# Four slots for the normalised rows, and three squares and scalings ahead of the first hi and lo parts

## The diff under test

`xn` gets four slots instead of two, in space that was free. A tile's square now waits for the transposes of the tile four before it. The load of the gain `g_mix` is issued after the loads of the first two row tiles instead of after the first. In the list, the front of tile 2 moves ahead of the back of tile 0, the back of tile 1 ahead of the first split, and the front of tile 3 behind the back of tile 2. GpSimd's masking of the spatial weights is tied to another item, so that it still follows the root of tile 3.

```diff
+XN_SLOTS = 4
...
-    s = [("front", 0), ("front", 1), ("back", 0), ("front", 2), ("split", 0), ("back", 1),
-         ("front", 3), ("back", 2), ("split", 1), ("front", 4), ("back", 3), ("front", 5),
+    s = [("front", 0), ("front", 1), ("front", 2), ("back", 0), ("back", 1), ("split", 0),
+         ("back", 2), ("front", 3), ("split", 1), ("front", 4), ("back", 3), ("front", 5),
          ("block", 0, 0), ("back", 4), ("front", 6), ("block", 0, 1), ("back", 5), ("front", 7),
...
-        xn = work[:, 0:2048].rearrange("p (s c) -> p s c", s=2)
+        xn = work[:, 0:4096].rearrange("p (s c) -> p s c", s=XN_SLOTS)
...
             load_rows(0)
+            load_rows(1)
             sp.dma_start(gain[:, :], a["g_mix"][0].partition_broadcast(P)).then_inc(gain_landed, 16)
-            load_rows(1)
             load_rows(2)
...
-                if item == ("back", 2):
+                if item == ("split", 1):
                     pool.wait_ge(wsp_landed, 16)
                     pool.wait_ge(rstd_ready, 4)
...
-                src = xn[rows, i % 2, :] if r < ROWS else xn_ffn[rows, :]
+                src = xn[rows, i % XN_SLOTS, :] if r < ROWS else xn_ffn[rows, :]
...
-                if 2 <= r < ROWS:
-                    act.wait_ge(turned, r - 1)
+                if XN_SLOTS <= r < ROWS:
+                    act.wait_ge(turned, r - XN_SLOTS + 1)
```

More of the change, by code:

```diff
@@ L1402, in norm_front @@
                     act.wait_ge(cat_lo, ROWS)
-                if 2 <= r < ROWS:
-                    act.wait_ge(turned, r - 1)
+                if XN_SLOTS <= r < ROWS:
+                    act.wait_ge(turned, r - XN_SLOTS + 1)
                 if ROWS < r < 2 * ROWS:
                     act.wait_ge(turned, r)
-                dst = xn[rows, i % 2, :] if r < ROWS else xn_ffn[rows, :] if r < 2 * ROWS else squares(r)
+                dst = xn[rows, i % XN_SLOTS, :] if r < ROWS else xn_ffn[rows, :] if r < 2 * ROWS else squares(r)
                 nc.scalar.activation(dst, src, ACT.Square,
@@ L1762, in norm_front @@
                 dve.wait_ge(rstd_ready, r + 1)
-                dst = xn[rows, i % 2, :] if r < ROWS else xn_ffn[rows, :] if r < 2 * ROWS else src
+                dst = xn[rows, i % XN_SLOTS, :] if r < ROWS else xn_ffn[rows, :] if r < 2 * ROWS else src
                 nc.vector.scalar_tensor_tensor(out=dst, in0=src, scalar=rstd[rows, r:r + 1],
```

## The computation

```python
def rms_norm(x, g, eps=1e-6):
    xf = x.astype(jnp.float32)
    y = xf * lax.rsqrt(jnp.mean(xf * xf, axis=-1, keepdims=True) + eps)
    return (y * g.astype(jnp.float32)).astype(x.dtype)
...
hp = rms_norm(yp, g_mix[l])
q, k, v, u, g = project(hp, w_in[l])      # z = h @ w_in
...
yp = yp + jnp.concatenate([a, m], axis=-1) @ w_out[l]
...
yp = yp + swiglu(rms_norm(yp, g_ffn[l]), w_gate[l], w_up[l], w_down[l])
y_prompt = rms_norm(yp, g_final)
```

## Baseline

| | |
|---|---|
| time, median of 3 runs | 1074.29 us (1074.25 to 1074.33) |
| profiled execution | 1073.38 us, span 1071.6 us |
| TensorE matmul (PE) busy | 1021.3 us, 95% of the span |
| TensorE weight load (PEld) busy | 933.3 us, 87% |
| VectorE (DVE) busy | 624.4 us, 58% |
| ScalarE (ACT) busy | 390.9 us, 36% |
| GpSimd (POOL) busy | 384.9 us, 36% |

### Profiler output for the unedited kernel

One profiled execution on the slowest core, in us unless ns is written; L12 is line 12 of the kernel. 1 busy time (PEld: TensorE's weight loads), 2 busy tenths in 40 slices (PEclk: granted clock), 3 DMA queues, 4 the chain that ended last, 5 costly groups with the idle time before them and its releaser, 6 DMA issues.

```text
span 1071.6 us, 19541 instructions
## 1 busy us (share of the span) xinstructions
PE 1021.3 (95%) x7160; PEld 933.3 (87%) x7160; DVE 624.4 (58%) x943; ACT 390.9 (36%) x763; POOL 384.9 (36%) x445
## 2 busy tenths in 40 slices
PE   5999999999999699999999999999999399999996
PEld 4999998888887699999999999999999177877785
DVE  5376547665444767666766666676566434554524
ACT  5412244444232443333333333333335334324331
POOL 2010100000000448677676677586572100021045
PEclk9999999999999899999999999999999699999999
DMA  7311331102223335365364364454547968777714
GB/s 264 103 42 42 80 83 44 39 1 74 84 99 104 111 92 159 116 182 156 98 197 138 108 194 138 120 175 127 150 128 272 319 253 286 253 252 258 275 40 162
DMA packets 176258, 155.84 MB, mean 145 GB/s; under 512 B 22352, under 2 KB 143760, under 8 KB 176208
## 3 DMA queue, kind: packets, MB, share of 16 engines
q1 hardware_dynamic: 176208, 155.16, 45.7%
HBM read 114.17 MB, written 41.06 MB: 145 GB/s over the span
## 4 chain that ended last, share of the span: by engine, by line
PE 88%; DVE 4%; DMA 4%; POOL 1%; issue 1%; ACT 1%; SPq 0%; POOLq 0%; ACTq 0%; DVEq 0%
PE ps L1031 27%; PE ps L1032 27%; PE ps L1033 27%; PE ps L1068 1%; PE ps L1362 1%; DMA xd_in<-act_scratch 1%; PE ps L1203 1%; PE ps L1181 1%; DMA out_state_gmlp_v_sample<-work 1%; DMA y_acc_odd<-in_w_down 1%; PE ps L1165 1%; DMA act_scratch<-act_sums 1%; DVE work L1829 1%; DVE ln_st L1823 1%; DVE work L1840 0%
## 5 line engine op out<-in xcount | busy, mean ns | idle before, releaser
L1031 PE MATMUL ps<-x_forms,w_forms 128*128 128x256 f32 (+1 forms) x1232 | 353.4, 287 | 9.7 <-DVE w_forms L1744 7.6
L1032 PE MATMUL ps<-x_forms,w_forms 128*128 128x256 f32 (+1 forms) x1232 | 354.3, 288 | 0.0
L1033 PE MATMUL ps<-x_forms,w_forms 128*128 128x256 f32 (+1 forms) x1232 | 353.1, 287 | 0.0
L1031 PEld LDWEIGHTS ps<-x_forms,w_forms 128*128 128x128 f32 x1232 | 235.7, 191 | 10.3 <-DVE w_forms L1744 5.8
L1033 PEld LDWEIGHTS ps<-x_forms,w_forms 128*128 128x128 f32 x1232 | 235.5, 191 | 0.0
L1032 PEld LDWEIGHTS ps<-x_forms,w_forms 128*128 128x128 f32 x1232 | 235.1, 191 | 0.0
L1031 PE MATMUL ps<-w_dn,x_dn 128*128 128x512 f32 x308 | 121.6, 395 | 0.0
L1032 PE MATMUL ps<-w_dn,x_dn 128*128 128x512 f32 x308 | 120.1, 390 | 0.0
L1033 PE MATMUL ps<-w_dn,x_dn 128*128 128x512 f32 x308 | 119.9, 389 | 0.0
L1744 DVE TENSOR_TENSOR w_forms<-w_sums,w_forms 128x512 fp32r<-128x512 f32 x88 | 74.4, 846 | 67.1 <-ACT w_forms L1568 66.7
L1744 DVE TENSOR_TENSOR w_dn<-wd_in,w_dn 128x1024 fp32r<-128x1024 f32 (+1 forms) x42 | 50.4, 1201 | 98.1 <-ACT w_dn L1684 98.0
(11 more groups left out here) (234 smaller groups left out, 2070.8 us busy)
## 6 DMA issues: line engine op xcount, KB each, us to landing
xd_in<-act_scratch SPq DMA_DIRECT2D x35, 512.0 KB, 7.0
t_raw<-in_w_down SPq DMA_DIRECT2D x88, 128.0 KB, 2.6
act_scratch<-act_sums SPq DMA_DIRECT2D x22, 512.0 KB, 4.1
y_acc_odd<-in_w_down SPq DMA_DIRECT2D x22, 512.0 KB, 4.7
wd_in<-t_scratch SPq DMA_DIRECT2D x20, 512.0 KB, 7.2
wd_in<-in_w_down SPq DMA_DIRECT2D x15, 512.0 KB, 6.2
stage<-in_w_in SPq DMA_DIRECT2D x28, 256.0 KB, 3.4
w_stage_even<-in_w_gate SPq DMA_DIRECT2D x22, 256.0 KB, 3.3
```

What stands on the lines that cost most here:

```text
L1031: mm(out, wh, xh, start=first, stop=False, skip_group_check=onto)
L1032: mm(out, wh, xl, start=False, stop=False, skip_group_check=onto)
L1033: return mm(out, wl, xh, start=False, stop=last, skip_group_check=onto)
```

## A guess before measuring

TensorE was taken to bound the kernel after the head; a fourth turn 2.0 us late, slightly reduced in case faster matmuls start at the old time, gave 1076.1 us, range 1074.7 to 1077.4 us.

## On the chip

The kernel needs nearly the same time, 0.2% more.

The changed kernel takes 1077.04 us (median of 17 runs), the kernel before, measured beside it, 1075.03 us: ratio 1.002, 95% interval 1.0011 to 1.0028, so 1.2 to 3.0 us slower. A second comparison, made with the experiments, gave 1077.77 against 1074.87 us, ratio 1.0031, interval 1.0019 to 1.0044.

What follows compares the result with a forecast made beforehand.

Steps and rivals of the forecast that it cites:

- a late fourth row tile: Head, before the first projection block: fourth turn at about 20.4 us instead of 18.34 us, 2.0 us late.
- The chain behind the third turn: Head: hi part 0.9 us, square to scaling 2.2 us, scaling and start of the fourth turn 1.3 us, together 4.4 us.
- Where the third turn ends: Head, TensorE: third turn from 14.0 to 16.0 us, after the first lo part; breaking even needed an end near 13.9 us.
- The start of the sum: Head: the old fourth turn at 18.34 us, against which about 20.4 us was counted as 2.0 us late.
- The discount for the clock: TensorE after the head: if faster matmuls start at the old time, about half the 2.0 us returns, so a slightly lower forecast.
- That nothing later takes up the loss: After the head: TensorE busy all 20.00 us from 40 to 60 us, so a later head moves the end by nearly as much.
- The rival forecast: Head: two adjoining turns raise the clock early, later turns take half their 1.97 us, block on time or slightly earlier, 1073.8 us.

## Review

### Why the prediction was right

**The forecast.** It was 1076.1 us, 1.8 us above the 1074.29 us then on record for the kernel before. Measured were 1077.04 against 1075.03 us, 2.0 us slower, and 1077.77 against 1074.87 us, 2.9 us slower. The reason given, a late fourth row tile, is the one that the runs show. The 0.9 us between 1076.1 and 1077.04 us are mostly the kernel before, which itself measured 0.7 us higher than its first three runs. Part of the closeness is luck, as told below; and the ratios of 1.002 and 1.0031 lie so near 0.2% that the forecast's choice between within 0.2% (0.57) and slower by over 0.2% (0.40) was not tested.

**The main cause.** In these sections a tile's turn is its eight transposes on TensorE, the hi part the rounded copy on ScalarE behind them, the lo part the remainder on VectorE, and the old head the first 40 us as the kernel before runs them. The change makes the kernel 2.0 us slower because the fourth row tile, which must be turned before the first projection block, is squared only after the third tile's hi part. ScalarE works its list in order, so hi part, square, root and scaling now follow the third turn one after the other, and TensorE idles 4.46 us there instead of 1.80 us. The fourth turn starts at 20.19 us, against 17.74 to 18.34 us in five traces with the old head, and the first projection matmul at 21.81 against 19.36 to 19.96 us. With this move alone in the old kernel the idle time was 4.45 us and the kernel 2.8 us slower; with it alone undone in the changed kernel the fourth turn came back to 18.71 us and the loss was 1.4 us (0.1 to 2.4). What causes that rest, the gain's later load or the third tile's earlier front, was not separated; the third tile's earlier front was never run alone.

The Trainium skill, "PSUM — Partial Sum Buffer", section "Engine vs sequencer instructions", calls the queues of ScalarE, VectorE and GpSimd strict FIFO. The trace agrees: with the same loads and slots and the order put back, the fourth tile's square ran at 14.89 us, so its rows and slot were there, and in the changed kernel it ran at 16.68 us, right behind the hi part that stood ahead of it.

**The chain behind the third turn** (hi part, square, root, scaling) was predicted at 4.4 us: 4.46 and 4.45 us in the two traces of the changed kernel. This was the term that carried the forecast, and all its parts had rows in the old profile.

**Where the third turn ends.** The prediction had it from 14.0 to 16.0 us; it ended at 15.74 us (14.67 and 1.07) in one trace and 15.72 us (13.78 and 1.94) in the other. In the second trace both terms came out. In the first, two errors cancelled, which is luck: the gain was assumed to land where the second tile had, at 7.86 us, but the first scaling began at 8.59 us (7.67 us in the second trace), and the turn ran in half the time.

**The start of the sum.** The fourth turn was forecast 2.0 us late against 18.34 us, that of the one trace then known. That is the latest of five traces with the old head; against the middle one, 17.83 us, the measured 20.19 and 20.17 us are 2.3 us late.

**The gain's later load** is a second cause, though not one that adds to the first. In the old order it alone moved the first scaling to 8.36 us, the fourth turn to 19.79 us and the time by 1.6 us. In the new order the third turn waits for the first lo part behind the third scaling anyway: with the gain's load put back in the changed kernel the first scaling ran at 6.77 us, but the third turn still at 14.58 us (13.78 and 14.67 us in the changed kernel's two traces), and the kernel was 3.6 us slower than before, no better than the whole change.

**The four slots** by themselves show no effect (ratio 1.0002, interval 0.9989 to 1.0015), and the list gives a reason: in the old order ScalarE has the hi part of the tile before ahead of the square, which wants the same turn.

**The discount for the clock** did not stand. The prediction took 0.2 us off the 2.0 us in case TensorE's clock rose at the old time. The first pair of traces seemed to bear this out, since the turn of the fifth tile was 1.23 us late (25.00 against 23.77 us) after a fourth turn 1.85 us late. But the fifth turn began at 22.72 to 23.77 us in five traces with the old head and at 25.00 and 25.49 us in two with the new one, so the middles, 23.17 and 25.25 us, are 2.1 us apart and most of the lag is still there. At the first transpose of the second norm, where the second half of the kernel begins, the old head stands at 268.1 to 269.3 us, the new one at 270.0 and 271.1 us: the middles are 268.5 and 270.6 us, a lag of 2.1 us, close to the 2.0 us measured. With five and two traces, single pairs lie from 0.7 to 3.0 us apart.

**That nothing later takes up the loss** was argued from a stretch of 20 us only (40 to 60 us, TensorE busy throughout). Near 850 us TensorE does wait, 17.55 us for a load in the kernel before. This wait ended at 852.22 us before and at 855.88 us after the change, and was not shorter (18.39 us): the load comes later with the rest. The forecast left this wait out, so that nothing later absorbed the loss was right without having been shown.

**The rival forecast**, a block that starts on time or earlier (1073.8 us), rested on a clock raised early by two adjoining turns. In one of the two traces the third turn was indeed fast, 1.07 us; in the other it took 1.94 us. The speed did not help, since 4.46 idle microseconds later the fourth turn took 1.97 us again, at a granted clock of 0.50 (from 20.1 to 22.2 us).

**What the profiled pair overstated.** The spans differ by 3.4 us, of which only 0.7 us are there at 270 us (270.0 against 269.3). Another 0.6 us is there where TensorE's wait for the next stage's first operands ends, at 374.68 against 373.35 us. The rest, 2.3 us, lies between there and the end of the wait for the load near 850 us: there the changed kernel ran 3.4 us longer at half clock near 375 us and waited 0.84 us longer for the load. The stretch of 20.5 us at half clock near 840 us costs little itself, as TensorE stands idle for most of it; from the end of this wait on both need the same time (219.4 us before, 219.1 us changed). The unchanged kernel has both in other executions: one of its traces reaches the second norm at the same 269.3 us as the first one and still ends 2.8 us later (span 1074.4 against 1071.6 us). Whether the change makes these stretches more frequent was not settled: all six traces with a changed head have the one near 375 us, and three of five with the old head. The runs at equal granted clock bear on it. At 0.984 the mean is 1075.1 us over 27 runs of the kernel before and 1077.8 us over 9 of the changed one, so a loss stays where the clock is the same; at 0.981 it is 1076.4 and 1076.9 us (5 and 8 runs), so its size at equal clock is open.

### What to carry to other kernels

Moving work "ahead" in a list that in-order engines share moves something else behind it. Before reordering a prologue, name the operation that the saturated engine's first long block waits for, and follow its own chain back through each engine's order; an earlier square of tile three is worth nothing if tile four is the one that is waited for. More buffers help only if the wait on a buffer is what ends last. A stretch without idle time shows that a loss stays there; whether a later wait takes it up has to be read from that wait itself. For differences of 0.2%, one trace on each side is not enough to place the lag: several of the same kernel show which part of it belongs to the change.

### What the runs showed that was not expected

The same unchanged kernel differs by up to 2.8 us after the head. With this go a longer wait for the load (19.37 against 17.55 us) and stretches at half clock, which begin during or just after a wait of TensorE (near 375 us for VectorE's first lo parts of that stage, near 840 us for a load). The start of the fourth turn differs by up to 0.6 us. The wait near 375 us was 2.03 and 2.13 us in the two traces without a stretch at half clock behind it, and 2.25 to 2.73 us in the nine with one; no run shows whether that is the reason.

The number of slow matmuls at the start also varies: with the old head the matmuls started 0.32 us apart until 23.60 us in one trace and until 22.02 us in another, and mostly 0.16 to 0.19 us apart from then on. The Trainium skill, "TensorE: Matmul & The Clock Gate", Part 1, says that the count of slow matmuls changes from run to run in one and the same kernel; these traces agree.

The clock column has a gap in the head. Windows from 20 to 23.5 us, before and then changed:

```profile
20.00:23.50 3.50, 3.50 (x13) 3.50 (x12) 2.78 (x3) 2.06 (x3) 1.90 (x4) 1.00 0.31 123
```

```profile
20.00:23.50 3.50, 3.31 (x13) 3.31 (x14) 2.78 (x3) 1.30 (x2) 2.22 (x3) 0.50 0.48 158
```

In both stretches the projection matmuls start 0.32 us apart (from 20.42 us on before, from 22.28 us on changed), yet one says full clock (2.4 GHz) and the other half (1.2 GHz). For the head, compare the spacing of equal matmuls and not this column alone.
